# The last attention layer of a two-block model on one core: seven dense groups evicted and split a tick later

## What was changed

Three things change, all in the last attention layer.
1. The seven groups kk1, kk2, qq1, qq2, kv1, kv2 and qmb (`LATER`) are treated as the `TICKED` stages of the first layer are: the step "g" of theirs is TensorE's alone. Their split and eviction come a tick later, behind B and E of the next tick. ScalarE does the split, then a kv eviction; VectorE does the eviction, then the split.
2. In the tick of memory head 0 (t = 12), E of head 11 stands ahead of B.
3. Output group 2 is begun ahead too: four products in tick 15, four in tick 16, four in tick 17; its step after the ticks makes the last four.

```diff
+LATER = tuple((stage, i) for i in (1, 2) for stage in ("kk", "qq", "kv")) + (("qmb", 0),)
+
+
+def ticked(stage, i):
+
+    return stage in TICKED or (stage, i) in LATER
...
-    heads = [("sb", h) for h in range(12)] + [("memb", h) for h in range(4)]
-    st += ticks(heads, lambda t: more[t])
+    more[15] += [("ahead", 2, 0, 0)]
+    more[16] += [("ahead", 2, 1, 0)]
+    more[17] += [("ahead", 2, m, 4) for m in range(2)]
+
+    def last_layer(heads):
+
+
+        n = len(heads)
+        out, made = [], []
+        for t in range(n + 2):
+            ends = [("E", *heads[t - 1])] if 1 <= t <= n else []
+            turns = t < n and heads[t] == ("memb", 0)
+            out += starts(heads, t)
+            out += [("D", *heads[t - 2])] if t >= 2 and heads[t - 2][1] % 2 else []
+            out += [("C", *heads[t - 1])] if 1 <= t <= n else []
+            out += ends if turns else []
+            out += [("B", *heads[t])] + ([("P", *heads[t])] if heads[t][0] in SOFTMAX else []) if t < n else []
+            out += [] if turns else ends
+            for g in made:
+                out += [("sh", *g), ("ev", *g), ("sl", *g)]
+            made = [g[1:] for g in more[t] if g[0] == "g"]
+            out += more[t]
+        return out
+
+    st += last_layer([("sb", h) for h in range(12)] + [("memb", h) for h in range(4)])
...
-                if stage not in TICKED:
+                if not ticked(stage, i):
                     splits(GROUP[stage, i])
...
-                if s[0] == "g" and s[1] not in TICKED or s[0] == "ev":
+                if s[0] == "g" and not ticked(*s[1:]) or s[0] == "ev":
                     group(*s[1:])
...
-                if stage not in TICKED and (stage != "brs" or i == 0):
+                if not ticked(stage, i) and (stage != "brs" or i == 0):
                     splits(GROUP[stage, i])
```

## What the kernel has to compute

```python
def sb_layer(x, mem, k_sh, v_sh, mem_norm, norm_mix, w_q, w_mem_kv, w_out, norm_ffn, w_gu, w_down):
    proj = rmsnorm(x, norm_mix) @ w_q
    q_sb, q_mem = proj[..., :768], proj[..., 768:]          # 12 heads of 64, 4 heads of 64
    sb_out = stick_breaking_attention(q_sb, k_sh, v_sh)
    mk, mv = memory_kv(mem, mem_norm, w_mem_kv)
    mem_out = memory_attention(q_mem, mk, mv)
    x = x + jnp.concatenate([sb_out, mem_out], axis=-1) @ w_out
    return x + swiglu(rmsnorm(x, norm_ffn), w_gu, w_down)
```

## Where the time went without the edit

| what | before |
|---|---|
| median of 3 runs | 1107.99 us (1107.97 to 1108.13) |
| span of the profiled execution, first to last instruction | 1105.9 us |
| TensorE busy | 1080.5 us, 98% |
| VectorE busy | 815.1 us, 74% |
| ScalarE busy | 632.8 us, 57% |
| GpSimd busy | 98.7 us, 9% |
| mean granted TensorE clock | 0.997 |
| TensorE's share of the chain that ended last | 70% |

### Profiler output for the unedited kernel

How to read it: one execution, slowest core, us unless ns; L and a number is a source line. 1 busy time by engine, 2 the same in 40 slices (tenths; PEclk the granted TensorE clock), 3 DMA queues, 4 the chain that set the end, 5 groups by cost and what they waited for, 6 DMA issues and landing times.

```text
span 1105.9 us, 19448 instructions
## 1 busy us (share of the span) xinstructions
PE 1080.5 (98%) x7444; PEld 980.5 (89%) x7444; DVE 815.1 (74%) x1332; ACT 632.8 (57%) x1046; POOL 98.7 (9%) x112
## 2 busy tenths in 40 slices
PE   8999999999999999999999999999999999999997
PEld 8986999999999999988979888888899778888886
DVE  6856898668777999956765888876756447888654
ACT  6675767556657666644335655545567545555453
POOL 0000211056200333300000000000000000000000
PEclk9999999999999999999999999999999999999999
DMA  9345533455545556456426555445643036554451
GB/s 355 142 165 187 209 136 107 173 192 198 183 161 190 177 180 233 154 182 221 162 77 228 177 191 191 165 158 183 233 149 136 17 117 231 188 191 166 166 189 47
DMA packets 33899, 190.97 MB, mean 173 GB/s; under 512 B 3916, under 2 KB 7268, under 8 KB 16676
## 3 DMA queue, kind: packets, MB, share of 16 engines
q1 hardware_dynamic: 33252, 188.95, 48.4%
q10 hardware_dynamic: 576, 1.05, 0.3%
HBM read 187.86 MB, written 2.12 MB: 172 GB/s over the span
## 4 chain that ended last, share of the span: by engine, by line
PE 70%; DVE 16%; ACT 7%; issue 5%; DMA 1%; DVEq 1%; SPq 0%; ACTq 0%
PE bank L949 26%; PE bank L960 14%; PE bank L961 7%; DVE w_lo L1938 7%; DVE acc L2352 3%; PE S L960 3%; PE bank L1009 3%; ACT w_hi L1498 2%; PE O L960 2%; PE T L960 2%; PE S L961 2%; PE bank L1018 1%; PE O L1394 1%; PE O L961 1%; DVE pr L2332 1%
## 5 line engine op out<-in xcount | busy, mean ns | idle before, releaser
L1938 DVE TENSOR_TENSOR w_lo<-ring,w_hi 128x1024 fp32r<-128x1024 f32 (+2 forms) x354 | 379.3, 1113 | 97.9 <-ACT w_hi L1498 96.7
L1498 ACT ACTIVATE w_hi<-ring 128x1024 fp32r<-128x1024 f32 (+2 forms) x354 | 322.6, 961 | 192.7 <-PE bank L949 125.2
L949 PE MATMUL bank<-xhl,w_hi 128*128 128x256 f32 x1792 | 321.0, 282 | 1.9 <-DVE w_lo L1938 1.5
L949 PEld LDWEIGHTS bank<-xhl,w_hi 128*128 128x128 f32 x1792 | 273.4, 188 | 6.3 <-issue 4.9
L949 PE MATMUL bank<-xhl,w_lo 128*128 128x256 f32 x896 | 250.3, 279 | 0.0
L960 PE MATMUL bank<-hid,w_hi 128*128 128x512 f32 x528 | 184.9, 394 | 3.3 <-DVE w_lo L1938 2.9
L949 PEld LDWEIGHTS bank<-xhl,w_lo 128*128 128x128 f32 x896 | 168.8, 188 | 0.0
L961 PE MATMUL bank<-hid,w_lo 128*128 128x256 f32 x528 | 147.8, 280 | 0.0
L960 PE MATMUL bank<-xhl,w_hi 128*128 128x512 f32 x352 | 124.9, 392 | 1.3 <-DVE w_lo L1938 1.2
L960 PEld LDWEIGHTS bank<-hid,w_hi 128*128 128x128 f32 x528 | 99.2, 188 | 28.5 <-issue 6.0
L961 PE MATMUL bank<-xhl,w_lo 128*128 128x256 f32 x352 | 99.3, 282 | 0.0
(11 more groups left out here) (354 smaller groups left out, 1941.1 us busy)
## 6 DMA issues: line engine op xcount, KB each, us to landing
ring<-w_up SPq DMA_DIRECT2D x22, 1024.0 KB, 4.8
ring<-w_upa SPq DMA_DIRECT2D x22, 1024.0 KB, 4.8
ring<-w_upb SPq DMA_DIRECT2D x22, 1024.0 KB, 4.8
ring<-w_gate SPq DMA_DIRECT2D x12, 1024.0 KB, 4.9
ring<-w_down SPq DMA_DIRECT2D x16, 704.0 KB, 4.0
ring<-w_downa SPq DMA_DIRECT2D x16, 704.0 KB, 4.1
ring<-w_downb SPq DMA_DIRECT2D x16, 704.0 KB, 4.2
ring<-w_xbc SPq DMA_DIRECT2D x6, 1024.0 KB, 5.0
```

The costliest lines, as they stand in the source:

```text
L949: last = mm(out, lhs, rhs, start=(start and k == 0 and (a, b) == (0, 0)), **kw, stop=(whole and k == ks[-1] and (a, b) == (1, 0)))
L1498: A(w_hi[:, q % 2, a:e], raw[:, a:e], ACT.Copy).then_inc(hi_ready, 1)
L1938: last = V.tensor_tensor(w_lo[:, q % 2, a:e], raw[:, a:e], w_hi[:, q % 2, a:e], ALU.subtract)
```

## Forecast, written ahead of the run

TensorE, busy 98% of the span, was taken as the bound. Waits of +5.35 and one clock fall of 1.3 made +6.6 on the 1105.9 span, 1112.5; the median, 2.1 above, 1114.6 us; range 1111.0 to 1116.6.

## Timing with the edit

| | before | after |
|---|---|---|
| median of the runs | 1107.97 (1107.83 to 1108.13, 5 runs) | **1115.34** (1114.83 to 1117.69, 5 runs) |
| profiled execution, own time | one of 1107.97 to 1108.13 | 1116.21 |
| its span | 1105.9 | 1114.4 |

The account below looks back on a forecast made before the run.

Parts of the forecast that it names:

- qq2: In tick 5, TensorE waits 2.9 us for the deferred split that group qq2 needs, queued behind D, B and E.
- kk2's split of the next tick: In tick 6, TensorE waits 1.1 us ahead of kv2 for kk2's split, queued behind B of head 6.
- qmb's: The memory scores wait 1.85 us for qmb's deferred eviction.
- Given back: Deferral removes the wait before B, so delays at the scores of heads 2 and 3 and smaller ones return 1.75 us.
- Part 2: E of head 11 ahead of B of memory head 0 saves 0.5 us; the wait moves to the transposes behind.
- Part 3: Twelve output group 2 products issued early fill waits, -1.55 us, but add a 2.5 us wait in up-projection 0: +0.95.
- The waits: Sum of TensorE's wait changes over the three parts: 4.9 - 0.5 + 0.95 = +5.35 us.
- One fall: TensorE's clock falls to 1.2 GHz once, after the 2.9 or 2.5 us wait, costing 1.3 us; chance 0.36.
- no fall: Rival: the clock stays at full and the waits alone count, 1113.3 us; chance 0.28.
- The covered case: Rival: ScalarE reaches qq2's split early enough, so the deferral is covered: 1104.2 us, or 1106.7 with the last wait; chance 0.04.
- the case that does less than it says: Rival: group halves still hold ScalarE and VectorE in place; parts 2 and 3 alone give +0.45, 1108.4 us; chance 0.03.
- The last wait: The 2.5 us wait in up-projection 0; a rival had it missing, 1110.8 us or 1112.1 with a fall, chance 0.10.

Follow-up runs that it names:

- filled_waits: The changed kernel with extra products of constants ahead of qq2, the memory scores and the last pair of up-projection 0: 1113.48 us, ratio 1.0044 to the kernel before.
- keep_kv1_kk2: The changed kernel, but kv1 and kk2 evicted and split in place, the other five groups still deferred: 1111.01 us, ratio 1.0025 to the kernel before.
- keep_qq1_qmb: The changed kernel, but qq1 and qmb evicted and split in place, the other five groups still deferred: 1114.04 us, ratio 1.0048 to the kernel before.
- turn_only: The kernel before with only E of head 11 put ahead of B of memory head 0: 1107.93 us, ratio 0.9995.
- kk1_turn_six_two: Kernel before with kk1 deferred, E of head 11 first, six output group 2 products ahead, two of tick 13's moved before memory head 0's transposes: 1104.94 us.
- defer_only: The changed kernel with only the deferral of the seven groups, E of head 11 and output group 2 as before: 1114.87 us, ratio 1.0061 to the kernel before.
- ahead_only: The kernel before with only the twelve products of output group 2 issued ahead: 1110.63 us, ratio 1.0017.

## Review

### Why the prediction was right

1115.34 lies in the range, 0.7 above the forecast of 1114.6. The case, waits with one fall, is the one that the runs around the median had as far as their times tell; none of them was profiled. Part of the closeness is luck: the waits came out 0.3 under their term and the clock 1.0 over its own, and the two errors offset each other.

- **qq2, forecast 2.9:** 2.81. kk2's split of the next tick, **1.1:** 0.89. qq1's eviction, **0.8:** 0.64. qmb's, **1.85:** 1.89. The bracket of a row leaves out about 0.1 of a wait counted start against start, as the prediction noted for the old ones. filled_waits and keep_kv1_kk2 show that the queue of splits makes the first two.
- **Given back, 1.75 by the deferral:** the size holds. From the stage's first products to the memory scores filled_waits takes 80.80 us and the kernel before 75.96, 4.84 more, with new waits of 6.2 in it by their brackets, or 6.6 with the 0.1 that each bracket leaves out; so 1.4 to 1.8 came back. kk1 alone gave 1.2 of it, and what each other group gave wasn't measured. That all seven had to be deferred for it was my reading, and it was too generous.
- **Part 2, -0.5 with the wait one block on:** 0.5 by the medians, within what can't be told from nothing. In the kernel after the wait is 0.52 and not 0.83, since the slow clock made the values late and so covered some of it: it is 0.48 in keep_kv1_kk2, whose clock falls there too, and 0.82 and 0.83 in keep_qq1_qmb, turn_only and filled_waits, whose clock doesn't fall there.
- **Part 3, -1.55 and +2.5:** both waits gone, and 2.31 in the new place, with every pass of the tail within 0.05 of where it was put.
- **The waits, +5.35:** 5.0 by filled_waits.
- **One fall, 1.3:** this term was undersized, in count more than in price. A fall cost 1.3, 1.6 (1.3 less what it covered) and 1.2 in the three places where it can be read; by the medians the falls cost 2.3. The runs had between one and three if their times are read so (1113.5 + 1.4 each: 1114.9, 1116.3, 1117.7). I named qq2's wait and the last one as the places; in the profiled execution it was qq2's and that of the memory scores, 1.89 long, the size of the 1.92 at the start that I had used as the nearest row and then not applied to it.
- **The rivals:** no fall is what filled_waits made, 5.0 over its kernel before for my 5.35. The covered case and the case that does less than it says are refuted by the rows of ScalarE, which is busy up to the split, and by the waits themselves. The last wait is there.

What stays open is why the same wait brings a fall in one kernel or run and none in another.

### What to carry to other kernels

Deferring an eviction or a split behind the next step's work frees that work, and makes whoever reads its result wait for the whole queue in front of it; so it has to be decided group by group, by the time between the consumer's wish and the end of that queue (here kk1 alone gave back 1.2 us, and all seven together cost 6.4, the fall of the clock with it). Where the bound engine is 98% busy, look for the wait that the moved work had covered, as in up-projection 0 and in kk1_turn_six_two: a block pulled forward takes its cover along. And price a long wait on TensorE with the clock that may fall behind it, which is work at half speed after the wait is over.

### What the runs showed of the hardware

Falls of the clock don't follow from the length of the wait alone. Behind waits of 2.8 us before qq2 it fell in each of the three profiles that had one (after, defer_only, keep_qq1_qmb); their lowest stretches of 2 us are 0.50, 0.50 and 0.56, and by the fourth stretch it is 1.00 again. Where the fall begins differs too: in the stretch from 844 to 846, in which each wait ends, the clock is 0.73 in defer_only and still 1.00 in the kernel after. Behind the 1.9 of the memory scores it fell in the kernel after and in keep_kv1_kk2 (0.50 at 876 to 878), but not in defer_only. Behind the 2.3 in up-projection 0 it fell in keep_qq1_qmb, and not in the kernel after, ahead_only or keep_kv1_kk2. The fall at the program's start isn't fixed either: in the profile of the kernel after that wait is 0.76 us and the stretches behind it have 1.00, with the same code; in defer_only a wait of 1.89 at 10.39 has no fall behind it. Nor does each fall cost the run time: the stage begins at 797.38 in the kernel before, behind such a fall, and at 797.79 in the kernel after, with none. No kernel was profiled twice, but by all this two executions of one kernel can differ by over 1 us in a stage without a change in any wait. A difference of that size wants several runs, and their mean clocks beside them.
